# A fourth slot for down weights in a streamed mixture of experts, with twelve experts unrolled in TensorE's loop

### Which function is being tuned?

```python
D_MODEL, N_EXPERTS, TOP_K, D_EXPERT = 1024, 32, 2, 512
...
    def expert_block(args):
        t_blk, e = args
        xb = xt[t_blk]
        g_, u_ = jnp.split(xb @ w_gu[e], 2, axis=-1)
        return (jax.nn.silu(g_) * u_) @ w_dn[e]

    y = lax.map(expert_block, (tok_buf.reshape(nblk, MOE_BLOCK), blk_e))
    y = y.reshape(cap, -1) * gate_buf[:, None].astype(y.dtype)
    return jax.ops.segment_sum(y, tok_buf, num_segments=n_tok)
```

### What does the change do?

The down weights get a fourth slot at the place "x". The small buffers that were there move to two other tensors (`MASK` and `small`), with a ring of three instead of four output buffers in layer 0. Down weights of expert 3 are loaded at the start of the stage; after that SyncE issues, for p from 3 on, the gate-up weights of expert p and then the down weights of expert p + 1, in straight code instead of a loop. Gate-up slots go by p modulo 3, down slots by p modulo 4, so that TensorE's loop now has two turns of twelve unrolled experts, and eight experts behind it.

```diff
@@ -162,7 +162,7 @@
         return v
 
     gu_w = [region(s * SLOT, KT, D) for s in range(3)]
-    dn_w = [region(s * SLOT + GU, DE // P, D) for s in range(3)]
+    dn_w = [region(at, DE // P, D) for at in (GU, SLOT + GU, 2 * SLOT + GU, PLACE["x"])]
     place = {name: region(at, KT, HALF) for name, at in PLACE.items()}
     X = region(X_AT, TILES, D)
     hT = region(PLACE["h"], KT, TOK)
@@ -212,7 +212,7 @@
 
 
     gu_loaded = [[sem(f"gu_loaded{s}_{half}") for half in range(2)] for s in range(3)]
-    dn_loaded = [sem(f"dn_loaded{s}") for s in range(3)]
+    dn_loaded = [sem(f"dn_loaded{s}") for s in range(4)]
     rw_loaded, gates_loaded = sem("rw_loaded"), sem("gates_loaded")
 
     WSRC = {"m_in": m_w_in[0], "m_out": m_w_out[0], "d_in": d_w_in[0], "d_out": d_w_out[0]}
@@ -1230,12 +1230,13 @@
     @phase
     def experts(layer, tiles):
         nt = len(tiles)
-        a0, YB = PLACE["x"], 4
-        xg, xT = region(a0, 256), region(a0 + 256, 256)
-        sg, av, aT = (region(a0 + 512 + i * P, P) for i in range(3))
-        yb = region(a0 + 1024, YB * 256)
-        both = region(a0 + 1024 + YB * 256, 2, nt * B)
-        pick = region(a0 + 1280 + YB * 256, nt, B)
+        YB = 3
+        flat = MASK[:].rearrange("p a b -> p (a b)")
+        xg, xT = flat[:, 0:256], flat[:, 256:512]
+        sg, av, aT = (flat[:, 512 + i * P:512 + (i + 1) * P] for i in range(3))
+        both = flat[:, 896:896 + 2 * nt * B].rearrange("p (o n) -> p o n", o=2)
+        pick = flat[:, 1152:1152 + nt * B].rearrange("p (t n) -> p t n", t=nt)
+        yb = small[:, P:P + YB * 256]
         key = slot_key[:, :, 0:nt]
         rows = [S1[:, 0, :], S1[:, 1, :], G[:, 0, :], G[:, 1, :]]
         picked, gath, xg_c, xt_t, xt_c, gu_mm, si_, a_, at_t, at_c, dn_mm, yc, yst, oh, kd = (sem(f"moe{layer}_{n}") for n in (
@@ -1260,20 +1261,15 @@
         with nc.Block() as block:
             @block.sync
             def _(sp):
-                def refill(p, s, i):
-
+                load_down(sp, layer, expert_at(sp, 3), 3)
+                for p in range(3, NE):
                     nb, t0 = blocks_of(sp, p - 3)
-                    e = expert_at(sp, p)
+                    e, e_next = expert_at(sp, p), expert_at(sp, min(p + 1, NE - 1))
                     sp.wait_ge(gu_mm, t0 + nb)
-                    load_gate_up(sp, layer, e, s)
-                    sp.wait_ge(dn_mm, t0 + nb)
-                    load_down(sp, layer, e, s)
-
-                with sp.Fori(1, NE // 3) as i:
-                    for s in range(3):
-                        refill(i * 3 + s, s, i)
-                for s in range(NE % 3):
-                    refill(NE // 3 * 3 + s, s, NE // 3)
+                    load_gate_up(sp, layer, e, p % 3)
+                    if p + 1 < NE:
+                        sp.wait_ge(dn_mm, t0 + nb)
+                        load_down(sp, layer, e_next, (p + 1) % 4)
 
             @block.gpsimd
             def _(pool):
@@ -1304,11 +1300,12 @@
                         last = pe.transpose(bank[0][:, hf * P:(hf + 1) * P], xg[:, hf * P:(hf + 1) * P], ident[:])
                     last.then_inc(xt_t, 1)
 
-                def one_block(t, s, i):
+                def one_block(t, z, i):
+                    s, f_s = z % 3, z % 4
                     pe.wait_ge(xt_c, t + 1)
                     for k in range(KT):
                         if k % (KT // 2) == 0:
-                            pe.wait_ge(gu_loaded[s][2 * k // KT], (i + layer * N_OF[s] + 1) * 16)
+                            pe.wait_ge(gu_loaded[s][2 * k // KT], (i * 4 + z // 3 + layer * N_OF[s] + 1) * 16)
                         w = gu_w[s][:, k, :].rearrange("p (h n) -> p h n", h=2)
                         lhs = xT[:, (k % 2) * P + (k // 2) * B:(k % 2) * P + (k // 2) * B + B]
                         for q in range(4):
@@ -1320,27 +1317,27 @@
                     pe.transpose(bank[2][:, 0:P], av, ident[:]).then_inc(at_t, 1)
                     turn_rows(t + 1)
                     pe.wait_ge(at_c, t + 1)
-                    pe.wait_ge(dn_loaded[s], (i + layer * N_OF[s] + 1) * 16)
+                    pe.wait_ge(dn_loaded[f_s], (i * 3 + z // 4 + layer * NE // 4 + 1) * 16)
                     pe.wait_ge(yc, t + 1)
                     for f in range(DE // P):
                         for q in range(4):
                             last = pe.matmul(bank[3][32 * q:32 * q + 32, 0:256], aT[:, f * B:(f + 1) * B],
-                                             dn_w[s][:, f, q * 256:(q + 1) * 256], start=(f == 0), stop=(f == DE // P - 1),
+                                             dn_w[f_s][:, f, q * 256:(q + 1) * 256], start=(f == 0), stop=(f == DE // P - 1),
                                              skip_group_check=True)
                     last.then_inc(dn_mm, 1)
 
-                def expert(e, s, i):
+                def expert(e, z, i):
                     nb, t0 = blocks_of(pe, e)
                     with pe.Fori(0, nb) as j:
-                        one_block(t0 + j, s, i)
+                        one_block(t0 + j, z, i)
 
                 gather(0)
                 turn_rows(0)
-                with pe.Fori(0, NE // 3) as i:
-                    for s in range(3):
-                        expert(i * 3 + s, s, i)
-                for s in range(NE % 3):
-                    expert(NE // 3 * 3 + s, s, NE // 3)
+                with pe.Fori(0, NE // 12) as i:
+                    for z in range(12):
+                        expert(i * 12 + z, z, i)
+                for z in range(NE % 12):
+                    expert(NE // 12 * 12 + z, z, NE // 12)
 
             @block.vector
             def _(dve):
@@ -1399,19 +1396,19 @@
     def experts_summed(layer, tiles):
 
         nt = len(tiles)
-        a0 = PLACE["x"]
-        xg, xT, shareT = region(a0, 256), region(a0 + 256, 256), region(a0 + 512, nt * P)
-        columns_to = region(a0 + 256, 256 + nt * P)
-        sg, av, aT = (region(a0 + 768 + i * P, P) for i in range(3))
-        yb = region(a0 + 1152, 256)
-        both = region(a0 + 1408, 2, nt * B)
-        pick = region(a0 + 1536, nt, B)
-        gated = region(a0 + 1600, 2, nt, B)
-        share = region(a0 + 1728, nt, 4, B)
-        key_gated = region(a0 + 1984, 2, nt)
+        flat = MASK[:].rearrange("p a b -> p (a b)")
+        xg, xT, shareT = flat[:, 0:256], flat[:, 256:512], flat[:, 512:512 + nt * P]
+        columns_to = flat[:, 256:512 + nt * P]
+        sg, av, aT = (flat[:, 768 + i * P:768 + (i + 1) * P] for i in range(3))
+        both = flat[:, 1152:1152 + 2 * nt * B].rearrange("p (o n) -> p o n", o=2)
+        pick = flat[:, 1280:1280 + nt * B].rearrange("p (t n) -> p t n", t=nt)
+        key_gated = flat[:, 1344:1344 + 2 * nt].rearrange("p (o n) -> p o n", o=2)
+        yb = small[:, P:P + 256]
+        gated = small[:, 384:384 + 2 * nt * B].rearrange("p (o t n) -> p o t n", o=2, t=nt)
+        share = small[:, 512:512 + nt * P].rearrange("p (t a n) -> p t a n", t=nt, a=4)
         key = slot_key[:, :, 0:nt]
         rows = [S1[:, 0, :], S1[:, 1, :]]
-        tmp = [MASK[:, b, :].rearrange("p (j n) -> p j n", j=nt) for b in range(2)]
+        tmp = [region(PLACE["x"] + HALF * b, nt, 256) for b in range(2)]
         picked, gath, xg_c, xt_t, xt_c, gu_mm, si_, a_, at_t, at_c, dn_mm, yc, oh, kd = (sem(f"moe{layer}_{n}") for n in (
             "picked", "gathered", "gathered_copied", "rows_turned", "columns", "gate_up", "silu", "hidden", "hidden_turned",
             "hidden_columns", "down", "copied", "one_hot", "key_moved"))
@@ -1429,19 +1426,14 @@
         with nc.Block() as block:
             @block.sync
             def _(sp):
-                def refill(e, s, i):
-
+                load_down(sp, layer, 3, 3)
+                for e in range(3, NE):
                     nb, t0 = blocks_of(sp, e - 3)
                     sp.wait_ge(gu_mm, t0 + nb)
-                    load_gate_up(sp, layer, e, s)
-                    sp.wait_ge(dn_mm, t0 + nb)
-                    load_down(sp, layer, e, s)
-
-                with sp.Fori(1, NE // 3) as i:
-                    for s in range(3):
-                        refill(i * 3 + s, s, i)
-                for s in range(NE % 3):
-                    refill(NE // 3 * 3 + s, s, NE // 3)
+                    load_gate_up(sp, layer, e, e % 3)
+                    if e + 1 < NE:
+                        sp.wait_ge(dn_mm, t0 + nb)
+                        load_down(sp, layer, e + 1, (e + 1) % 4)
                 for q in range(4):
                     cols = slice(256 * q, 256 * q + 256)
                     sp.wait_ge(added, q + 1)
```

### What does the profiler show before the change?

The page is one execution under the profiler, slowest core; times in us unless marked ns, Lnnn a source line. Parts: engine busy times, 40 slices in busy tenths (PEclk is TensorE's granted clock), DMA queues, the critical chain, the costliest instruction groups (busy, mean ns, idle before and its releaser), DMA issues. The chain is left out here.

```text
span 1701.3 us, 35448 instructions
## 1 busy us (share of the span) xinstructions
PE 1319.8 (78%) x14226; PEld 856.6 (50%) x14227; DVE 654.0 (38%) x1703; ACT 405.1 (24%) x755; POOL 80.9 (5%) x99
## 2 busy tenths in 40 slices
PE   3899998888799987878864498986778696666665
PEld 1577786676455544444433376654644353333332
DVE  1777535863221111111112788068532132222222
ACT  2311113422222221222212313154121121111111
POOL 1000000000000000000002004200000000000000
PEclk8999999998899999999988699998889998999998
DMA  9587216154399999999996644462479999999997
GB/s 358 192 296 248 99 50 254 43 202 194 151 414 417 416 419 418 414 418 418 417 416 266 232 175 149 149 247 73 171 286 423 420 422 420 423 424 422 422 420 293
DMA packets 112569, 514.13 MB, mean 302 GB/s; under 512 B 13846, under 2 KB 15247, under 8 KB 96127
## 3 DMA queue, kind: packets, MB, share of 16 engines
q1 hardware_dynamic: 104066, 502.77, 73.6%
q0 software_dynamic: 8240, 10.50, 1.8%
q10 hardware_dynamic: 204, 0.07, 0.0%
HBM read 497.65 MB, written 15.60 MB: 302 GB/s over the span
## 5 line engine op out<-in xcount | busy, mean ns | idle before, releaser
L1491 PE MATMUL bank<-arena 128*32 128x256 f32 x2176 | 152.2, 431 | 125.0 <-DMA arena<-in_e_w_gu_dram 118.0
L1315 PE MATMUL bank<-arena 128*32 128x256 f32 x3008 | 187.1, 401 | 69.0 <-DMA arena<-in_e_w_gu_dram 52.0
L253 PE MATMUL bank<-place_r 128*128 128x512 f32 x512 | 206.7, 404 | 15.5 <-DVE place_r L248 11.2
L254 PE MATMUL bank<-place_r 128*128 128x512 f32 x512 | 202.4, 395 | 0.0
L255 PE MATMUL bank<-place_r 128*128 128x512 f32 x512 | 202.1, 395 | 0.0
L1315 PEld LDWEIGHTS bank<-arena 128*32 128x32 f32 x3008 | 100.9, 114 | 150.0 <-DMA arena<-in_e_w_gu_dram 58.0
L1491 PEld LDWEIGHTS bank<-arena 128*32 128x32 f32 x2176 | 72.7, 121 | 200.2 <-DMA arena<-in_e_w_gu_dram 135.3
L1369 DVE TENSOR_TENSOR arena<-arena,bank 128x128 f32<-128x128 f32 x47 | 13.5, 288 | 304.4 <-ACT arena L1388 304.4
L253 PEld LDWEIGHTS bank<-place_r 128*128 128x128 f32 x512 | 97.9, 191 | 45.2 <-issue 12.2
L1562 DVE TENSOR_TENSOR arena<-arena,bank 128x128 f32<-128x128 f32 x34 | 9.8, 288 | 261.5 <-ACT arena L1593 261.5
L255 PEld LDWEIGHTS bank<-place_r 128*128 128x128 f32 x512 | 97.8, 191 | 21.3
(11 more groups left out here) (320 smaller groups left out, 1638.8 us busy)
## 6 DMA issues: line engine op xcount, KB each, us to landing
arena<-in_e_w_gu_dram SPq DMA_DIRECT2D x128, 2048.0 KB, 30.6
arena<-in_e_w_dn_dram SPq DMA_DIRECT2D x64, 2048.0 KB, 34.2
arena<-in_ada_w_dram SPq DMA_DIRECT2D x24, 2048.0 KB, 7.9
arena<-in_m_w_in_dram SPq DMA_DIRECT2D x8, 2048.0 KB, 8.3
arena<-in_d_w_in_dram SPq DMA_DIRECT2D x6, 2048.0 KB, 8.1
ys<-S SPq DMA_DIRECT2D x1, 8192.0 KB, 33.8
ys<-arena POOLq DMA_DIRECT2D x47, 128.0 KB, 10.3
arena<-in_m_w_out_dram SPq DMA_DIRECT2D x2, 2048.0 KB, 11.5
```

What stands on the lines that cost most here:

```text
L253: pe.matmul(to, lh, rl, start=start, stop=False)
L254: pe.matmul(to, ll, rh, start=False, stop=False)
L1315: last = pe.matmul(bank[1][32 * q:32 * q + 32, 0:256], lhs, w[:, :, q * P:(q + 1) * P], start=(k == 0), stop=(k == KT - 1), skip_group_che ...
L1491: last = pe.matmul(bank[1][32 * q:32 * q + 32, 0:256], lhs, w[:, :, q * P:(q + 1) * P], start=(k == 0), stop=(k == KT - 1), skip_group_che ...
```

### How fast was the old version?

| | us |
|---|---|
| time, median of 3 runs | 1708.16 (1707.12 to 1712.88) |
| the profiled execution's own time | 1702.9 |
| its span in the profile | 1701.3 |
| TensorE busy (matmul) | 1319.8 |
| VectorE busy | 654.0 |
| ScalarE busy | 405.1 |
| DMA queue of SyncE: 502.77 MB | 73.6% of 16 engines' span |

### What was expected?

The prediction took the stream of expert weights to bound both expert stages, not TensorE. Its path terms summed to 0 us per stage, as the last gate-up half lands behind just as many loads; forecast 1707 us, range 1700 to 1713.

### What happened to the run time?

The kernel now needs 0.86% more time.

The changed kernel took 1722.12 us (median, 1718.19 to 1723.04), the kernel before 1710.2 us in the runs beside it (1707.12 to 1712.88). The ratio is 1.0086, with a 95% interval of 1.006 to 1.0112. The profiled execution took 1718.19 us with a span of 1716.6 us.

The account below looks back on a forecast made before the run.

Parts of the forecast that it names:

- The weight stream sets the end of both expert stages: Both expert stages: expert weights, not TensorE, set the end; DMA busy share 1.01 at 416 and 421 GB/s.
- The early down load wins nothing, since the last awaited load is now at the end of the stream: Head of each stage: some 5 us of down load leaves the stream, but behind the landing that counts; 0 us per stage.
- The moved buffers change no size on the path: Small buffers moved for the fourth down slot: no size on the path changes.
- The larger unrolled code falls where TensorE has 52 to 118 us of slack: TensorE's expert loops: larger code falls into its waiting time; loop turns cost at most about 1 us each today.
- The strongest way to the slower side: Each stage's first block and last expert: fetching twenty experts' straight code delays TensorE some 4 us each; 1716 us; slower 0.19.

### Why was the prediction wrong?

The forecast was 1707 us with 57% on no change, in a range of 1700 to 1713 us. Measured were 1722.12 us against 1710.2 us, a ratio of 1.0086 (1.006 to 1.0112). The main cause is the unrolling of twelve experts: alone, on the old slots, order and buffers, it made the kernel slower by as much, 1.0094 (1.0059 to 1.0129). TensorE's loop grew from 54 to 217 KB of code, which was then fetched again during both expert stages, by the DMA engines that stream the weights.

- **The weight stream sets the end of both expert stages: right.** The profile after shows the same unbroken stream up to each end, and TensorE waits 105.2 us for gate-up weights in the second stage, 118.0 us before.
- **The early down load wins nothing, since the last awaited load is now at the end of the stream: the runs agree on the whole.** With early load, new order and moved buffers but a short loop the kernel took 1710.62 us, 1.0014 (0.9987 to 1.004). The interval runs from 0.13% faster to 0.4% slower and leaves no room for the 0.86%. Its second stream was 0.8 us longer than before, its first 4.7 us, which stays open (below).
- **The moved buffers change no size on the path: right, by the same kernel.** The prediction did not name the ring of three output buffers. Alone it gave 1.0 (0.9981 to 1.0019), although ScalarE's waits for stores rose from 26.2 to 215.1 us.
- **"The larger unrolled code falls where TensorE has 52 to 118 us of slack": this is the step that failed.** It counted the code's cost on TensorE, as stalls of about 1 us that slack can hide. The stalls were longer than that, 6.96 and 3.27 us at a jump back of the changed kernel's loop, and still did not break the stream; and with all 32 experts straight, without that jump, the kernel was slower all the same, 1.0067 (1.0043 to 1.0091). But the code has to travel. The instruction queue moved 1.67 MB instead of 0.64 MB, in the second stage 38 packets of 16 KB instead of 5, each about 1.05 us of a DMA engine. The full stream, a share of 1.01, leaves such an engine no spare time to catch up. TensorE gets a load when the last of the 16 engines has brought its share, so the delays add up to the end of the stage: there the DMA share stood near 0.5 from 1692 to 1698 us, half of the engines being late, and the last gate-up half was multiplied from 1699.65 us on. Some 33 packets more at 1.05 us over 8 engines make 4.3 us, an estimate that leaves out that weight packets beside fetched code also took longer; the streams, from the first refill to the last gate-up half, grew by 5.3 us in the first stage and 5.5 us in the second.
- **The strongest way to the slower side named the right cause at the wrong place.** It had TensorE wait for code at each stage's first block and last expert, some 4 us each, 1716 us in all, and weighed slower at 19%. What was late was the last weight load, once per stage.

The cause follows the fetching, not the unrolling. With six experts unrolled the loop stayed resident in the first stage (9 packets, stream 0.6 us longer) and was fetched again in the second (44 packets, 7.25 us longer, with half of the DMA engines late at its end); the ratio was 1.0044 (1.0018 to 1.007). And it follows it with other code as well: 4000 memsets of GpSimd in the second stage, 0.25 MB on another instruction queue with TensorE's code untouched, made the stream 13.8 us longer: some 3 us by a gap at its start, where VectorE was held up, and about 11 us at its end, where one DMA engine of 16 was still busy after all the others.

The Trainium skill's page "Runtime: NRT & Kernel Launch", section "Instruction fetch mechanics", says that TensorE's instruction memory holds 128 KiB, is refilled in blocks of 16 KiB through a DMA queue of the sequencer's own, and that the cost is mostly hidden. The 16 KB packets agree, and so do a loop of 54 KB that is not fetched again and one of 217 KB that is; the loop of 108 KB, also under 128 KiB, stayed in the first stage and was fetched again in the second, which that size alone does not explain. "Mostly hidden" holds for TensorE and not for a kernel whose DMA engines are full: there the measurement decides, 5 to 7 us per stage. The same section calls full unrolling preferable; here 32 straight experts measured 1.0067.

Two things stay open. In the kernel with the early load and the short loop the first stage's stream was 4.7 us longer too, with one or two late engines; SyncE's refills had become straight code there as well, but that was not run by itself. And behind the first stage the last output store landed 8.2 us after its copy in the changed kernel, 4.9 us before. With the ring of three alone it took 4.9 us, with twelve experts unrolled alone 8.0 us and with 32 straight 16.7 us, so this goes with the fetched code as well and not with the ring, but how is not shown.

### What carries over to other kernels?

Where a full DMA stream sets the end, code is a load like any other: compare the instruction queues of the two profiles, and keep loops that run under the stream well below the size at which they are fetched again (here 54 KB stayed, 108 KB stayed in one stage only, 217 KB did not). A slack of 100 us on the computing engine says nothing about a cost that falls on the DMA engines. At the end of a stream look at the DMA share in windows of 2 us: a plateau at one half or one sixteenth says that some engines are late, and how many.

### What did the runs show of the hardware that was not expected?

By these traces the pieces of one instruction queue do not spread evenly over the 16 DMA engines. Those of TensorE's queue (q8) left the share at 0.49 to 0.52 at the end of the stream, as eight late engines would; those of q14 left it at 0.06, as one would. So the 0.17 MB of GpSimd code that came under the stream cost it about 11 us, where 0.54 MB more of TensorE code (38 packets instead of 5) cost 5.5 us.

Back-to-back memsets on GpSimd held VectorE for up to 24.75 us at a time, in an instruction on 128x4 elements that reads and writes SBUF. In the window 1246 to 1256 us GpSimd had 356 of them, so one such wait lasted over some 880 memsets (356 x 24.75 / 10):

```profile
1246.00:1256.00 10.00, 0.00 (x0) 0.00 (x0) 9.93 (x4) 0.10 (x1) 10.00 (x356) 0.50 0.01 2
```

The Trainium skill's page "SBUF — State Buffer", section "SBUF: two separate sides", tells of a port pair that a GpSimd instruction and a VectorE instruction in a two-port mode lock against each other for a whole instruction. The trace agrees that one engine held up the other, for far longer than one instruction; that it was this port pair is not shown.
